# Attention outputs computed as value columns by queries, two units at a time, and turned back by quads

**Trace summary.** The page is one execution under the profiler, slowest core; times in us unless marked ns, Lnnn a source line. Parts: engine busy times, 40 slices in busy tenths (PEclk is TensorE's granted clock), DMA queues, the critical chain, the costliest instruction groups (busy, mean ns, idle before and its releaser), DMA issues.

```text
span 1937.1 us, 32590 instructions
## 1 busy us (share of the span) xinstructions
PE 1881.1 (97%) x11780; PEld 1779.8 (92%) x11780; DVE 1154.5 (60%) x2728; ACT 712.4 (37%) x1424; POOL 608.3 (31%) x460
## 2 busy tenths in 40 slices
PE   7989999999999999999999999999999999999995
PEld 6879999877769999999998889999999999999995
DVE  5259999998675666676764664333333334433336
ACT  5335544223334555555564342222222222222212
POOL 4216654234233444444332022222222222222214
PEclk9999999999998999999999999999999999999998
DMA  6423333333447444444322331111111111111104
GB/s 201 121 61 92 94 97 87 86 104 90 115 112 170 100 100 100 100 100 89 68 66 97 128 118 57 44 48 44 43 43 43 43 43 43 43 43 47 61 1 163
DMA packets 180396, 160.23 MB, mean 83 GB/s; under 512 B 101472, under 2 KB 148432, under 8 KB 180288
## 3 DMA queue, kind: packets, MB, share of 16 engines
q1 hardware_dynamic: 164816, 139.72, 25.6%
q10 hardware_dynamic: 15472, 19.09, 4.3%
HBM read 120.63 MB, written 39.27 MB: 83 GB/s over the span
## 4 chain that ended last, share of the span: by engine, by line
PE 89%; DVE 4%; DMA 1%; SPq 1%; ACT 0%; issue 0%; POOL 0%; DVEq 0%; POOLq 0%
PE ps L1034 20%; PE ps L2349 20%; PE ps L1821 20%; PE ps L1723 11%; PE ps L1701 6%; PE ps L1683 5%; PE ps L2068 5%; PE ps L1075 2%; DVE score L1010 1%; DVE top L1006 1%; DVE p_rstd L83 0%; DVE y L2298 0%; PE ps L2049 0%; PE ps L1915 0%; DMA v_a_p<-t_scr 0%
## 5 line engine op out<-in xcount | busy, mean ns | idle before, releaser
L2349 PE MATMUL ps<-hid_hi,weights 128*128 128x362 f32 (+1 forms) x1536 | 379.9, 327 | 0.0
L1821 PE MATMUL ps<-x2T_hi,weights 128*128 128x362 f32 (+1 forms) x1536 | 378.0, 326 | 0.0
L2286 DVE TENSOR_TENSOR total<-total,ps 128x364 f32<-128x364 f32 (+1 forms) x360 | 189.1, 532 | 139.9 <-PE ps L2349 139.9
L1821 PEld LDWEIGHTS ps<-x2T_hi,weights 128*128 128x128 f32 x1536 | 272.1, 188 | 0.1
L2349 PEld LDWEIGHTS ps<-hid_hi,weights 128*128 128x128 f32 x1536 | 270.4, 188 | 0.0
L1821 PE MATMUL ps<-x2T_lo,weights 128*128 128x362 f32 (+1 forms) x768 | 251.4, 327 | 0.0
L2349 PE MATMUL ps<-hid_lo,weights 128*128 128x362 f32 (+1 forms) x768 | 250.2, 326 | 0.0
L1034 PE MATMUL ps<-xT_hi,w 128*128 128x362 f32 (+1 forms) x960 | 246.1, 331 | 1.6 <-PEq L181 1.6
L2271 DVE TENSOR_TENSOR hidden<-hidden 128x362 f32<-128x362 f32 (+1 forms) x96 | 51.4, 536 | 293.6 <-ACT hidden L2246 293.6
L1808 POOL TENSOR_TENSOR weights<-down_raw,weights 128x512 fp32r<-128x512 f32 x64 | 83.7, 1310 | 380.9 <-ACT weights L1802 380.9
L1010 DVE MATCH_REPLACE8 score<-top,score 128x1024 f32<-128x1024 f32 (+5 forms) x208 | 198.5, 958 | 0.0
(11 more groups left out here) (190 smaller groups left out, 3333.6 us busy)
## 6 DMA issues: line engine op xcount, KB each, us to landing
q_raw<-q_scr SPq DMA_DIRECT2D x80, 256.0 KB, 5.3
w_raw<-in_w_in ACTq DMA_DIRECT2D x64, 256.0 KB, 3.0
up_raw<-in_w_up SPq DMA_DIRECT2D x64, 256.0 KB, 2.8
down_raw<-in_w_down SPq DMA_DIRECT2D x64, 256.0 KB, 2.6
gates<-gate_scr SPq DMA_DIRECT2D x34, 256.0 KB, 4.4
x_in<-in_x_prompt SPq DMA_DIRECT2D x16, 512.0 KB, 4.8
gate_scr<-stage SPq DMA_DIRECT2D x32, 256.0 KB, 3.1
q_scr<-stage SPq DMA_DIRECT2D x40, 181.0 KB, 3.1
```

The source lines that it names most:

```text
L1821: last = pe.matmul(ps[:, bank, 0:n], a[:, k, fs], b, start=(k == 0 and i == 0), stop=(k == KT - 1 and i == 2))
L2286: dve.tensor_tensor(out, out, more, ALU.add).then_inc(added, 1)
L2349: more = pe.matmul(ps[:, UP_BANKS + g % DOWN_BANKS, 0:n], a[:, f, cols], h, start=(f == 0 and i == 0), stop=(f == FT - 1 and i == 2))
```

**Starting point.**

- median of 3 runs: 1938.84 us (1937.76 to 1939.11)
- profiled execution: 1938.89 us, span 1937.1 us
- TensorE (PE) busy: 1881.1 us, 97% of the span
- weight loads (PEld) busy: 1779.8 us
- VectorE (DVE) busy: 1154.5 us
- ScalarE (ACT) busy: 712.4 us
- mean granted TensorE clock: 0.989
- attention stage in the trace: about 580 to 1034 us

**Task.**

```python
# branch A: sliding window of chunks, with meta keys and a sink per head
p = softmax(concatenate([s, sm, sink], axis=-1), axis=-1)
out = einsum('bkgqs,bskd->bqkgd', p[..., :s_len], v) + einsum('bkgqm,bmkd->bqkgd', p[..., s_len:s_len + M], mv)
# branch B: the same over all chunk-admissible keys that an indexer selected, one key/value head
...
y = W_o(sig(g_A) * o_A + sig(g_B) * o_B)
```

**Change tried.** The values become the stationary operand (65 columns), and the turned exponentials of two neighbouring units (256 columns) move. The result, 65 partitions by 128 columns a unit, fills one PSUM bank for a quad. ScalarE copies that bank to `out_t` (65 x 512), TensorE turns it back by four transposes into a second bank, and VectorE normalises from there, one step later. The double buffering of the output bank is gone.

```diff
-        T_BANK, O_BANK = 3, 6
+        T_BANK, OUT_T_BANK, O_BANK = 3, 6, 7
...
+            def copy_outputs(q):
+                act.wait_ge(valued, QUAD * (q + 1))
+                if q == 0:
...
+                if q >= 1:
+                    act.wait_ge(returned, q)
+                act.activation(out_t[0:COL], ps[0:COL, OUT_T_BANK, :], ACT.Copy).then_inc(out_copied, 1)
...
             for u in range(STEPS):
+                if u >= 7 and u % QUAD == 3:
+                    copy_outputs((u - 7) // QUAD)
                 if u >= 2 and u - 2 < UNITS:
                     copy_out(u - 2)
...
             def normalise(q):
...
-                dve.wait_ge(valued, q * QUAD + QUAD)
+                dve.wait_ge(returned, q + 1)
...
-                if u >= 7 and u % QUAD == 3 and u - 7 < UNITS:
-                    normalise((u - 7) // QUAD)
+                if u >= 8 and u % QUAD == 0:
+                    normalise((u - 8) // QUAD)
...
             def weigh_values(u):
...
-                if a == 0 and q >= 2:
-                    pe.wait_ge(normed, q - 1)
+                if a == 1 and q >= 1:
+                    pe.wait_ge(out_copied, q)
+                at, cols = (u - 1) % PT, slice((a - 1) * P, (a + 1) * P)
                 for j, (_, rows) in enumerate(tiles):
-                    last = pe.matmul(out_bank(q)[:, a, :], pt[0:rows, u % PT, j, :], values(u, j, rows), start=(j == 0),
-                                     stop=(j == len(tiles) - 1))
-                last.then_inc(valued, 1)
+                    last = pe.matmul(ps[0:COL, OUT_T_BANK, cols], values(u, j, rows), pt[0:rows, at:at + 2, j, :],
+                                     start=(j == 0), stop=(j == len(tiles) - 1))
+                last.then_inc(valued, 2)
+
+            def turn_outputs(q):
+                pe.wait_ge(out_copied, q + 1)
+                if q >= 1:
+                    pe.wait_ge(normed, q)
+                for a in range(QUAD):
+                    last = pe.transpose(out_bank[:, a, :], out_t[0:COL, a * P:(a + 1) * P], c["ident"][0:COL, 0:COL])
+                last.then_inc(returned, 1)
...
                 if u + 1 < UNITS:
                     score(u + 1)
-                if u >= 3 and u - 3 < UNITS:
+                if u >= 7 and u % QUAD == 3:
+                    turn_outputs((u - 7) // QUAD)
+                if u >= 4 and u % 2 == 0 and u - 3 < UNITS:
                     weigh_values(u - 3)
```

More of the change, by code:

```diff
@@ L522, in attention_layout @@
                  Q_RAW_AT, ("q_raw3", [P, 2, HEADS, P], F32), ("dist_b", [P, 2, PAIR_DIST], F32),
-                 ("neg", [P, 2, 2 * PAIRS], F32), ("neg_part", [P, 2, 2], F32), ("inv", [P, 2, QUAD], F32))
+                 ("neg", [P, 2, 2 * PAIRS], F32), ("neg_part", [P, 2, 2], F32), ("inv", [P, 2, QUAD], F32),
+                 ("out_t", [P, QUAD * P], F32))
 def projection(nc, top, c, b2, ws, kv, raw, ps, w_in, caches, cache_ki_b, attn_sinks, t_scr, q_scr, gate_scr, dist_scr):
@@ L1322, in attention @@
         valued, normed = sem("p3_valued"), kv["normed"]
+        out_copied, returned = sem("p3_out_copied"), sem("p3_returned")
         inv_ready = sem("p3_inv_ready")
@@ L1400, in queries @@
             return split_places(q_st[:, branch], q_raw[:, s % 2], halves(t))(rows)
-        def out_bank(q):
-            return ps[:, O_BANK + q % 2, 0:QUAD * COL].rearrange("p (a d) -> p a d", d=COL)
+        out_bank = ps[:, O_BANK, 0:QUAD * COL].rearrange("p (a d) -> p a d", d=COL)
+        out_t = kv["out_t"]
         def rows_of(i):
@@ L1567, in copy_out @@
                     act.activation(pt[:, u % PT, a:a + n, :], src, ACT.Copy).then_inc(copied_act, 1)
+            def copy_outputs(q):
+                act.wait_ge(valued, QUAD * (q + 1))
+                if q == 0:
+                    for n in range(MASKS - SCORES, MASKS):
+                        act.wait_ge(mask_stored[mask_slot(n)], 16 * (n // SCORES + 1))
+                if q >= 1:
+                    act.wait_ge(returned, q)
+                act.activation(out_t[0:COL], ps[0:COL, OUT_T_BANK, :], ACT.Copy).then_inc(out_copied, 1)
             def exp(u):
@@ L1631, in normalise @@
                 i = block_index[t, e]
-                dve.wait_ge(valued, q * QUAD + QUAD)
+                dve.wait_ge(returned, q + 1)
                 at = sum_column(q)
-                dve.reciprocal(inv[:, q % 2].unsqueeze(2), out_bank(q)[:, :, at:at + 1]).then_inc(inv_ready, 1)
+                dve.reciprocal(inv[:, q % 2].unsqueeze(2), out_bank[:, :, at:at + 1]).then_inc(inv_ready, 1)
                 dve.wait_ge(inv_ready, q + 1)
@@ L1640, in normalise @@
                 first = 1 if at == 0 else 0
-                dve.tensor_tensor(out, out_bank(q)[:, :, first:first + HD], scale, ALU.mult).then_inc(normed, 1)
+                dve.tensor_tensor(out, out_bank[:, :, first:first + HD], scale, ALU.mult).then_inc(normed, 1)
             dve.wait_ge(ws["group_done"], PROJECTED)
@@ L1653, in vector @@
                     mix.merged_lo(dve, 0)
+            normalise(QUADS - 1)
             i = BLOCKS - 1
@@ L1707, in weigh_values @@
                 q, a = divmod(u, QUAD)
-                if u == 0:
+                if u == 1:
                     pe.wait_ge(kv["values_loaded"], 16 * A_VALUES)
                     pe.wait_ge(kv["ones_set"], ONES)
-                if u == SECTION_END[0]:
+                if u == SECTION_END[0] + 1:
                     pe.wait_ge(late_rows_set, len(LATE_SETS))
                     pe.wait_ge(b_values_loaded, 16 * len(B_VALUES))
-                if u == SAMPLE_FROM:
+                if u == SAMPLE_FROM + 1:
                     pe.wait_ge(s_values_loaded, 16 * len(SAMPLE_VALUES))
```

**Effect.** New time over old: 1.0167, so slower.

The changed kernel took 1970.3 us (median of 4 runs, 1968.39 to 1972.16) against 1938.3 us before: a ratio of 1.0167, 95% interval 1.0155 to 1.0179, that is 32 us more. The profiled execution has a span of 1966.7 us.

What follows compares the result with a forecast made beforehand. TensorE was taken to bound the attention stretch. Value products 15 us dearer, turns of outputs 29 us and waiting for ScalarE's copy 4 us summed to 48 us more, so 1986 us, range 1955 to 2015 us.

Steps and rivals of the forecast that it cites:

- TensorE bounds the stage, so its work counts nearly in full: In the attention stretch: TensorE busy all 40 us of the window, VectorE 26, ScalarE 23, so its own work counts.
- A load of 128 stationary columns sets the pace of the old products: In the value products before: about 0.105 us a load, hiding 65 moving columns; 0.205 us a tile, 200 us together.
- The new products: 215 us, 15 us more than before: In the swapped value products: 488 of two records at 0.22 us, between 0.115 and 0.33 us, 215 us against 200.
- Turning back: 272 at 0.105 us, 29 us: New work on TensorE: 68 x 4 turns of outputs at about 0.105 us each, adding 29 us.
- Waiting: 4 us: At the turn of outputs: TensorE arrives before ScalarE's copy ends where units are short, 0.1 us a quad, 4 us.
- The other side, 1884 us, if columns moved at the 362-column rate: In the swapped products: 0.23 us each, 112 us; 88 us saved less 33 us added; faster was given 0.14.

**Why the prediction was right in its outcome and wrong in two of its terms.**

The main cause: the swap saves next to nothing, and what it needs around it costs 20 us of TensorE's work and about as much in new gaps, more than half of which went when the turn of outputs stood a step further behind ScalarE's copy (10.8 us). This comes from adding up, for every TensorE record of the attention (a float32 product of a key tile is two records), the time from its start to the start of the next one, here called what the record leads. The turns of outputs lead 20.4 us, gaps behind unchanged scores grew by 18.6 us, the products fell by 5.8 us and the other turns by 3.4 us: 29.8 us. The spans of the two profiled executions differ by 29.6 us (1937.1 to 1966.7 us), the medians by 32 us (1938.3 to 1970.3 us).

- **TensorE bounds the stage, so its work counts nearly in full.** Right. With every output turned twice the kernel took 1984.7 us, 14.4 us more than the changed kernel, or 0.053 us for each of 272 further turns, which start 0.062 us apart.
- **A load of 128 stationary columns sets the pace of the old products.** It fits the products, with the size off; no run changed the stationary columns alone. Records of one unit start 0.112 us apart, although they move only 65 columns; the first one behind a score leads only 0.070 us, perhaps because its load can run while the score still streams. The recorded load takes 192 ns with 128 columns and 138 ns with 65. The prediction took 0.1025 us for every record from a piece of the chain of waits with four records, one of them such a first one, and so put the old products at 200 us; they lead 228.8 us. At 0.112 us the 1952 records are 218.6 us, and the first ones take 8.9 us off. The prediction also left out the tiles of few keys: 72 of the 976 have 16 or 17 keys, and around such a tile the records lead 0.205, 0.161 and 0.201 us instead of 0.112 us, 16.6 us in all. Tiles of 80, 81 and 128 keys all keep to 0.112 us. The runs do not show why the small ones cost more.
- **The new products: 215 us, 15 us more than before.** This is the first term that failed, by its sign. The new record, 0.215 us with 256 moving columns, was forecast at 0.22 us; 976 of them are 210 us, and with their gaps they lead 223.0 us. Set against 228.8 us, that is 5.8 us less. The error lies mainly in the old side, 29 us too low; the new one was 8 us too low. The saving is of a kind that the prediction did not have: the pace gives 8.3 us, the cheap first records are lost (10.5 us), and as two units share a record there are half as many tiles of few keys (8.1 us less). The Trainium skill, "FP8 and Floating Point Precision", section "TensorE Precision Notes", gives true FP32 four passes; over two records of 256 columns at 2.4 GHz that is an estimated 0.213 us a record, and the trace agrees with 0.215 us.
- **Turning back: 272 at 0.105 us, 29 us.** Right that it is paid, too dear by 9 us: the four turns of a quad follow each other by 0.062 us and lead 20.4 us in all. The price was taken from the turn of exponentials, 0.109 us, read as the same load pace. But both have 128 stationary columns; the turn of exponentials moves 128 columns and that of outputs 65, and the time goes with the moving columns. A turn's load is recorded at 141 ns (median), a value load with as many columns at 192 ns. The Trainium skill, "TensorE: Matmul & The Clock Gate", section "LDWEIGHTS (loading the stationary operand)", has the load go by columns alone, at columns / 1.2 ns; the step from 65 to 128 columns of values agrees (54 ns measured, 52.5 ns by the skill), the turns' loads do not.
- **Waiting: 4 us.** This is the second term that failed: 18.6 us. It named one handshake, the turn behind ScalarE's 0.6 us copy, and sized it at 0.1 us a quad (over 68 quads that would be 6.8 us and not 4). The trace has 19.1 us of it in 55 places, counting weight loads. With the turn one step later that wait fell to 2.0 us and the kernel took 1959.5 us, 10.8 us less. It missed the other: a product of two units needs both units' exponentials at its first record, soon after ScalarE was given the second. With the swapped products alone, nothing copied or turned back, the kernel took 1950.45 us, 12 us over before, with 17.1 us of waiting for that copy in 52 places. Issuing the products one step later took the wait away, and that kernel needed 1928.7 us, 10 us under before, of which up to 9 us are a higher granted clock at the start of the stage (1.00 against 0.77 from 580 to 620 us). Over a stretch at full clock the step saves 14.5 us, and what is left of the swap is a draw with before (1.4 us less in 381.6 us). The two waits are not additive: in the changed kernel, where outputs are turned in between, the wait for the exponentials is only 4.0 us in 13 places.
- **The other side, 1884 us, if columns moved at the 362-column rate.** It did not come: at that rate a record would take 0.115 us, and it took 0.215 us.

The forecast, 1986 us, was 16 us too high: in the stage it was 48 - 30 = 18 us, made of 21 us too much on the products, 9 us too much on the turns of outputs and 3 us that the other turns fell unforecast, less 15 us too little on waits. That errors of both signs partly cancelled is luck.

What stays open: why moving ScalarE's copy of outputs behind its exponential cost all that the later turn had won (1971.78 us) is seen in the trace as 22.8 us of waiting for that copy, but no run varied its place further. No run put both the products and the turns of outputs a step later; from 1928.7 us without turning back and 20.4 us for the turns, an estimate is 1949 us, still more than before. The products of before, weighed two units at a time, took 1959.64 us, but three of its four runs had a mean granted clock of 0.980 to 0.982, against 0.988 to 0.989 before. The fourth, at 0.988, took 1949.27 us, and over the last 160 units, at full clock, this kernel needs 4.8 us more than before with next to no waits for copies (0.2 us). So weighing in pairs costs some microseconds by itself, 2.9 us of these 4.8 us in the products, where only every second unit still has a cheap first record; how much of the changed kernel's gaps are due to it is not shown.

**What to carry to other kernels.**

Before swapping stationary and moving operands, price both sides of each record: the load's pace by stationary columns and the stream's by moving columns, from starts of neighbouring records over whole units: here the first record behind other work was cheaper than the rest (0.070 against 0.112 us), and records around tiles of 16 keys were dearer (up to 0.205 us). When a swap merges two units of work into one instruction, its first record needs what the last of them produced; give that producer a whole step more, and look for the new gap behind instructions that did not change. Work that a reshaped result needs afterwards, here a copy and a turn, is paid nearly in full on an engine that has no idle time, and its consumer should stand a step behind its producer.

**What the runs showed of the hardware that was not expected.**

- A float32 product with 128 stationary columns ran at 0.112 us a record with 65 moving columns; one with 65 stationary columns at 0.215 us with 256 moving ones. A turn, at 128 stationary columns too, took 0.109 us with 128 moving columns and 0.062 us with 65.
- A product tile of 16 or 17 keys cost 0.23 us more than one of 80 to 128 keys, spread over the records around it, whether its two records moved 65 or 256 columns: 16.6 us for 72 tiles before, 8.5 us for 36 in the changed kernel. In the changed kernel these records lead 0.309, 0.268 and 0.305 us instead of 0.215 us.
- The granted clock at the start of the attention differed between kernels that do the same work before it. From 580 to 620 us it was 0.77 in the kernel before and 1.00 with the swapped products one step later; the swapped products alone and the changed kernel lie between:

```profile
580.00:620.00 40.00, 37.64 (x202) 27.32 (x200) 24.10 (x104) 19.23 (x38) 13.26 (x9) 0.91 0.81 167
```

```profile
580.00:620.00 40.00, 37.52 (x219) 27.32 (x218) 23.72 (x101) 20.54 (x42) 13.90 (x10) 0.95 0.75 168
```

Against 0.77 before, 0.95 gave the changed kernel up to 0.18 x 40 = 7.2 us back, so at equal clock it would have lost more than 32 us. A value below 1 means that part of the window ran at 1.2 instead of 2.4 GHz. It fell while TensorE was mostly idle, waiting for a load of values: the chain has 6.74 us of it from 573.12 us before, and 6.48 us from 572.48 us after, and from 578 to 580 us the clock was 0.50 in both. The runs do not show why the lower clock then lasted for different times.
